# Weight transfers of the second half issued by GpSimd's queue in place of the sync queue, in a hybrid mLSTM and MoBA layer on 8 cores

## The chip, the cores and the metric

The kernel runs as one program on the 8 cores of one Trainium2 chip. Cores 0 to 3 are one die, cores 4 to 7 the other. The metric is the time of the slowest core in microseconds, the median of several executions. Lower is better. All data are float32, and nothing moves between cores: every core reads its own streams from HBM.

## What is computed

One decoder layer on x of 256 tokens by 2048 features, cut from the reference:

```python
xn = rms_norm(x, norm_mix)
qa, ka, va, oa, if_pre, qb, kb, vb, gates = split(xn @ w_in)
h_a = rms_norm(mlstm(qa, ka, va, if_pre)) * sigmoid(oa)      # 4 heads
h_b = causal softmax attention(rms_norm(qb), rms_norm(kb), vb)  # 8 heads, ALiBi; one block of 256
merged = sigmoid(g_A) * (h_a @ w_branch_a) + sigmoid(g_B) * (h_b @ w_branch_b)
x = x + merged @ w_out
hn = rms_norm(x, norm_mlp)
x = x + square(relu(hn @ w_up)) @ w_down
```

The weights are w_in (2048 by 10248), w_branch_a and w_branch_b (1024 by 2048 each), w_out (2048 by 2048), w_up (2048 by 8192) and w_down (8192 by 2048).

## The kernel before

**Tiling.** A group of two cores owns 64 tokens. Each core of a group works out everything for these tokens up to the last product, and then half of the output columns. So each core reads nearly all weights: 208 chunks of 128 partitions by 2048 floats (1.05 MB each), in the order in which the tensor engine uses them. Chunks 0 to 95 are the front (`w_front`: the projections, then `wb` and `wa`, the two branch products, chunks 80 to 87 and 88 to 95). Chunks 96 to 207 are the back (`w_back`: `out` 96 to 111, `up` 112 to 175, `down` 176 to 207).

**Ring.** The chunks go through `ring`, 14 slots in SBUF; chunk c lies in slot c mod 14. From chunk 4 to chunk 197 two chunks make one unit and are one transfer of 2.1 MB; the first 4 chunks and the last 10 (from chunk 198) are transfers of one chunk, and chunk 207 is cut into 4 transfers. So at most 7 units are under way or in use.

**What orders it.** There is no planner; each engine has its instructions in an order written out by hand, and waits on semaphores. The sync engine (SP) issues every transfer (lines 309 to 327). Before the unit that ends with chunk c + n - 1 it waits until `used`, which the tensor engine raises by one at its last matmul on a chunk, is at least c + n - 14, that is, until the slots are free. The transfer raises `landed[slot]` by 16. The tensor engine's `chunk(c)` (line 783) waits for `landed[slot] >= 16 * landings(c)`; `landings` (line 108) counts the units that have gone through that slot up to this one. The matmuls on the chunks are those of `own_rows` (line 798): in the profile 16 records per unit of two chunks (4 matmuls of 512 columns for each chunk, each recorded as two).

**GpSimd** (POOL, from line 335) issues no transfer before the change. It makes an identity matrix and then the inverse root mean squares, each two small instructions (lines 346 and 347) behind a wait: the last two are `h_inv`, which follows the `va` product (used 80), and `x2_inv`, which follows the sum that the tensor engine spreads at line 1061, after the first 8 chunks of `up` (used 120). ScalarE waits for `x2_inv` before its first relu (line 542); the squares of this relu are turned by the tensor engine (line 830) after the next 4 chunks.

**Round chunk 96** the tensor engine does `wb`, a turn of the mLSTM rows, `wa`, a turn of `merged` (which waits for VectorE's gating and ScalarE's copy), and then `out`, with the input x added at lines 1042 and 1043.

Of the kernel before, what the change touches and what calls it, by code (L numbers as in the profile page):

```python
# [25 lines left out]
P = 128  # L26
# [30 lines left out]
CHUNK = 2048  # L57
LAST_PART = CHUNK // 4
RING = 14
# [4 lines left out]
FIRST, _at = {}, 0  # L64
# [3 lines left out]
N_CHUNKS = _at  # L68
N_FRONT = FIRST["out"]
# [4 lines left out]
def cut_into_units():  # L74

    first, size = [], {}
    c = 0
    while c < N_CHUNKS:
        slot, at = c % RING, 0
        for n in LAP:  # L80
            if at <= slot < at + n:
                break
            at += n
        n = at + n - slot
        if c < HEAD or c >= SINGLE:
            n = 1
        for end in LAST:
            if c + n > end > c:
                n = end - c
        first.append(c)  # L90
        size[c] = n
        c += n
    return first, size


UNITS, UNIT_SIZE = cut_into_units()
UNIT_OF = {c: u for u in UNITS for c in range(u, u + UNIT_SIZE[u])}
# [5 lines left out]
def length_of(first, last):  # L103

    return sum(P * (CHUNK * UNIT_SIZE[u] + GAP) for u in UNITS if first <= u < last)


def landings(c):

    return sum(1 for u in UNITS if u <= UNIT_OF[c] and u % RING == UNIT_OF[c] % RING)  # L110


END = {name: FIRST[name] + n for name, n in SIZES}
# [19 lines left out]
def build_program():  # L133
# [3 lines left out]
    w_front = nc.dram_tensor("w_front", [length_of(0, N_FRONT)], F32, kind="ExternalInput").ap()  # L137
    w_back = nc.dram_tensor("w_back", [length_of(N_FRONT, N_CHUNKS)], F32, kind="ExternalInput").ap()
    out = nc.dram_tensor("out_part", [P, N], F32, kind="ExternalOutput").ap()

    with ExitStack() as ctx:
        def sb(name, shape):
            return ctx.enter_context(nc.sbuf_tensor(name, shape, F32))

        def sem(name):
            return ctx.enter_context(nc.semaphore(name))
# [6 lines left out]
        ring = sb("ring", [P, RING, CHUNK])  # L153
# [106 lines left out]

        rstd_own = rstd[:, M:M + 1]
        landed = [sem(f"landed{i}") for i in range(RING)]
        tail_landed = [sem(f"tail_landed{i}") for i in range(4)]
        x_landed = [sem(f"x_landed{i}") for i in range(4)]
        small_landed, stored = sem("small_landed"), sem("stored")
# [2 lines left out]
        used = sem("used")  # L268
# [37 lines left out]

        @block.sync
        def _(sp):
            for c in range(N_CHUNKS):
                if c < 4:  # L310

                    sp.dma_start(x_rows[:, M * N * c:M * N * c + M * N], x_in[c]).then_inc(x_landed[c], 16)  # L312
                if c == 0:
                    sp.dma_start(small[:, :], small_in).then_inc(small_landed, 16)
                if c in UNIT_SIZE:
                    n = UNIT_SIZE[c]
                    if c + n > RING:
                        sp.wait_ge(used, c + n - RING)
                    w, at = (w_front, length_of(0, c)) if c < N_FRONT else (w_back, length_of(N_FRONT, c))
                    src = w[at:at + length_of(c, c + 1)].rearrange("(p n) -> p n", p=P)[:, 0:CHUNK * n]  # L320
                    if c < N_CHUNKS - 1:
                        sp.dma_start(ring[:, c % RING:c % RING + n, :].rearrange("p s n -> p (s n)"),  # L322
                                     src).then_inc(landed[c % RING], 16)
                if c == N_CHUNKS - 1:
                    for i in range(4):
                        a = LAST_PART * i
                        sp.dma_start(ring[:, c % RING, a:a + LAST_PART], src[:, a:a + LAST_PART]).then_inc(tail_landed[i], 16)
            for i in range(2):
                a = N // 2 * i
                sp.wait_ge(out_made, i + 1)  # L330
                sp.dma_start(out[:, a:a + N // 2], o_rows[:, a:a + N // 2]).then_inc(stored, 16)
            sp.wait_ge(stored, 32)

        @block.gpsimd
        def _(pool):
            steps = [0]

            def link(ins):

                steps[0] += 1  # L340
                ins.then_inc(pool_step, 1)
                pool.wait_ge(pool_step, steps[0])

            def inverse_rms(r, ss, count):

                link(pool.tensor_scalar(ss, ss, 1.0 / count, EPS, ALU.mult, ALU.add))
                return pool.tensor_tensor(r, ss, half_pow[:, 0:r.shape[-1]], ALU.pow)

            link(pool.memset(ident[:, :], 0.0))
            pool.affine_select(out=ident[:, :], in_=ident[:, :], compare_op=ALU.not_equal, fill=1.0, base=0,  # L350
                               pattern=[[-1, P]], channel_multiplier=1).then_inc(ident_made, 1)
            link(pool.memset(half_pow[:, :], -0.5))

            pool.wait_ge(ss_kept, 1)
            inverse_rms(rstd[:, :], x_ss[:, :], D).then_inc(rstd_made, 1)
            pool.wait_ge(rstd_made, 1)
            def key_factors(n):
                pool.wait_ge(k_squared, n + 1)
                r = k_r[:, n, :, :]
                link(inverse_rms(r.rearrange("p m h -> p (m h)"), k_ss[:, n, :, :].rearrange("p m h -> p (m h)"), DH))  # L360
                pool.tensor_tensor(r, r, rstd[:, 0:M].unsqueeze(2).to_broadcast([P, M, 4]), ALU.mult).then_inc(k_inv, 1)

            key_factors(0)
            pool.wait_ge(q_squared, 1)
            link(inverse_rms(q_r[:, :], q_ss[:, :], DH))
            pool.tensor_tensor(q_r[:, :], q_r[:, :], rstd_own.to_broadcast([P, JB]), ALU.mult).then_inc(q_inv, 1)
            key_factors(1)
            pool.wait_ge(h_squared, 1)
            inverse_rms(h_r[:, :], h_ss[:, :], DV).then_inc(h_inv, 1)
            pool.wait_ge(x2_sum_kept, 1)  # L370
            inverse_rms(x2_r[:, :], x2_sum[:, :], D).then_inc(x2_inv, 1)

        @block.scalar
        def _(act):
# [405 lines left out]
        def _(pe):  # L780
            def chunk(c):

                pe.wait_ge(landed[UNIT_OF[c] % RING], 16 * landings(c))
                return ring[:, c % RING, :]

            def own_rows(c0, chunks, tiles, width, feat, dst, first=0, last=None, ready=None, more=False):
# [42 lines left out]
            def turn(bank, i, src):  # L829
                return pe.transpose(ps[:, bank, P * i:P * i + P], src, ident[:, :])  # L830
# [25 lines left out]
            for m in range(M):  # L856
                last = pe.matmul(ps[:, 1, P * m:P * m + P], pos_wide[:, m, :], ident[:, :], start=True, stop=True)
# [16 lines left out]
            for r in range(4):  # L874
                for x_part in (xh, xl):
                    for q in range(P // IFW):
                        k = 4 * q + r
                        last = pe.matmul(ps[IFW * q:IFW * q + IFW, 5, 0:S], w_if[:, k, :], x_part[:, k, :].bitcast(F32),
                                         start=r == 0 and x_part is xh, stop=r == 3 and x_part is xl)
# [5 lines left out]
            for m in range(M):  # L885
                last = pe.matmul(ps[:, 5, 256 + IF * m:256 + IF * m + IF], if_part[:, P * m:P * m + P], if_sum[:, :], start=True, stop=True)
# [9 lines left out]
            for i in range(M):  # L896
                last = pe.matmul(ps[:, 5, 96:96 + NA], upto_own[:, i, :, :], lf[:, i, :], start=i == 0, stop=i == M - 1)
            last.then_inc(cum_made, 1)
            pe.wait_ge(q_scaled, 1)
            for j in range(JB):  # L900
                last = turn(4, j, qb_rows[:, DH * j:DH * j + DH])
# [13 lines left out]
            for j in range(JA):  # L915
                for m in range(M):
                    last = pe.matmul(ps[:, 5, S * j + P * m:S * j + P * m + P], a_wide[:, m, j, :], ident[:, :], start=True,
                                     stop=True)
# [7 lines left out]
            for j in range(JA):  # L926
                last = turn(1, j, qa_rows[:, DK * j:DK * j + DK])
# [3 lines left out]
            for j in range(JB):  # L931
                for h in range(HALVES):
                    last = pe.matmul(ps[T * h:T * h + T, 2 + j // 2, S * (j % 2):S * (j % 2) + S],  # L933
                                     qbT[:, j, T * h:T * h + T], kbT[:, JB * h + j, :], start=True, stop=True)
# [4 lines left out]
            for h in range(NA):  # L939
                for m in range(M):  # L940
                    last = turn(4 + h // 2, 2 * (h % 2) + m, ka_rows[:, m, DK * h:DK * h + DK])
            last.then_inc(ka_turned, 1)
            pe.wait_ge(p_scaled, 1)
            for m in range(M):
                for j in range(JB):
                    last = turn(2 + m, j, prob[:, j, P * m:P * m + P])
# [4 lines left out]
            for j in range(JA):  # L951
                for h in range(HALVES):
                    last = pe.matmul(ps[T * h:T * h + T, 4, S * j:S * j + S], qaT[:, j, T * h:T * h + T], kaT[:, JA * h + j, :],
                                     start=True, stop=True)
# [34 lines left out]
            for m in range(M):  # L989
                for j in range(JA):  # L990
                    last = turn(5, JA * m + j, decay[:, j, P * m:P * m + P])
# [10 lines left out]
            for j in range(JB):  # L1002
                last = turn(5, j, hb_rows[:, DH * j:DH * j + DH])
# [10 lines left out]
            for c in range(4):  # L1014
                last = turn(5, c, ha_rows[:, P * c:P * c + P])
# [69 lines left out]
            for t in range(2):  # L1085
                for q in range(2):
                    pe.wait_ge(tail_landed[2 * t + q], 16)
                    for h in range(HALVES):
                        a, z = LAST_PART * (2 * t + q) + N // 2 * h, N // 2 * q
                        last = pe.matmul(ps[T * h:T * h + T, 6 + q, z:z + N // 2], up_feat(UP_TILES - 2 + t, h),  # L1090
                                         ring[:, (N_CHUNKS - 1) % RING, a:a + N // 2], start=t == 0, stop=t == 1)
# [90 lines left out]
```

## Time and profile before

| | us |
|---|---|
| median of 3 executions | 659.62 (659.56 to 659.96) |
| the profiled execution | 659.69 |
| its span, first to last instruction, slowest core (core 4) | 658.1 |
| spans of the other cores | 656.3 to 657.8 |
| TensorE matmuls busy | 521.5 (79%) |
| VectorE, ScalarE, GpSimd busy | 95.0, 90.4, 8.9 |
| bytes moved by transfers | 220.99 MB, mean 336 GB/s |

The profile is of one execution and its slowest core. Times inside it count from the start of the span; 1.6 us of the execution lie around the span. "PEclk" is the clock granted to TensorE as a share of 2.4 GHz, "DMA share" the mean busy share of the core's 16 DMA engines. A row "x <- y" in the waits says that x waited for y.

### The profile page before, as it was taken

Reading aid. Unit: us, or ns where it says so; the run is one execution under the profiler, and the core shown is the slowest. Engines: PE = TensorE matmul, PEld = TensorE weight load, DVE = VectorE, ACT = ScalarE, POOL = GpSimd, SP = SyncE. Lnnn points to the kernel's source line nnn. Section 1 sums busy time; section 2 is a strip of 40 time slices with the busy share of each in tenths; the row PEclk is TensorE's granted clock in tenths of the full one; section 3 lists DMA queues with packets and bytes.
Section 4 is the critical chain, followed back from the end, with each engine's and each line's share of the span. In section 5 each row is a group of like instructions: output and inputs, shape, how many; then the busy total and the mean of one; then the engine's idle time right before and its main releaser. Section 6 shows DMA issues by size and latency. Waiting matters only on the chain.

```text
span 658.1 us, 6781 instructions; the slowest of 8 cores (656.3 to 658.1 us)
## 1 busy us (share of the span) xinstructions
PE 521.5 (79%) x2714; PEld 261.4 (40%) x2714; DVE 95.0 (14%) x182; ACT 90.4 (14%) x194; POOL 8.9 (1%) x22
## 2 busy tenths in 40 slices
PE   6999999997998989776786865776677576777675
PEld 4765846842957657322222322222222122222122
DVE  4823314350301001000000000000000000000000
ACT  3644325341202011000000000000000000000000
POOL 0010010000000000000000000000000000000000
PEclk8999999999999989989898899889888989888899
DMA  8999999999999999999999999999999999999995
GB/s 245 341 334 338 339 344 332 342 339 342 338 348 338 342 345 341 346 345 346 337 345 345 344 345 343 345 341 342 352 340 350 342 347 342 347 344 341 343 341 183
DMA packets 17454, 220.99 MB, mean 336 GB/s; under 512 B 1936, under 2 KB 2320, under 8 KB 3344
## 3 DMA queue, kind: packets, MB, share of 16 engines
q1 hardware_dynamic: 17424, 220.57, 98.0%
q8 instruction: 22, 0.36, 0.2%
q14 instruction: 8, 0.07, 0.0%
HBM read 220.30 MB, written 0.26 MB: 335 GB/s over the span
## 4 chain that ended last, share of the span: by engine, by line
DMA 74%; PE 21%; SPq 3%; issue 1%; DVE 1%; ACT 0%; DVEq 0%; ACTq 0%
DMA ring<-w_back 46%; DMA ring<-w_front 28%; PE ps L798 12%; SPq L322 2%; PE ps L809 2%; PE ps L812 2%; PE ps L813 2%; PE ps L966 1%; PE ps L967 1%; PE ps L968 1%; PE ps L830 1%; DVE w_parts L560 0%; SPq L312 0%; PE ps L933 0%; PE ps L1090 0%
## 5 line engine op out<-in xcount | busy, mean ns | idle before, releaser
L798 PE MATMUL ps<-ring,late 128*64 128x512 f32 x512 | 128.4, 646 | 59.5 <-DMA ring<-w_back 59.5
L798 PE MATMUL ps<-ring,y 128*64 128x128 f32 (+2 forms) x632 | 92.5, 445 | 28.4 <-DMA ring<-w_back 28.4
L798 PE MATMUL ps<-ring,xT_own 128*64 128x512 f32 (+1 forms) x448 | 94.0, 572 | 9.4 <-DMA ring<-w_front 9.3
L798 PEld LDWEIGHTS ps<-ring,late 128*64 128x64 f32 x512 | 43.8, 147 | 137.8 <-issue 137.8
L798 PE MATMUL ps<-ring,x_rows 128*64 128x512 f32 x256 | 66.6, 667 | 27.8 <-DMA ring<-w_front 14.7
L798 PEld LDWEIGHTS ps<-ring,y 128*64 128x64 f32 x632 | 44.1, 142 | 75.7 <-issue 70.9
L798 PEld LDWEIGHTS ps<-ring,xT_own 128*64 128x64 f32 x448 | 33.4, 138 | 65.8 <-issue 63.3
L798 PEld LDWEIGHTS ps<-ring,x_rows 128*64 128x64 f32 x256 | 22.4, 152 | 68.9 <-issue 68.9
L809 PE MATMUL ps<-w_parts,xh 128*128 128x512 f32 x96 | 39.0, 407 | 7.0 <-DVE w_parts L560 7.0
L812 PE MATMUL ps<-w_parts,xh 128*128 128x512 f32 x96 | 38.3, 399 | 0.0
L813 PE MATMUL ps<-w_parts,xl 128*128 128x512 f32 x96 | 38.2, 398 | 0.0
L560 DVE TENSOR_TENSOR w_parts<-ring,w_parts 128x512 fp32r<-128x512 f32 x48 | 31.7, 689 | 34.7 <-ACT w_parts L415 34.7
L415 ACT ACTIVATE w_parts<-ring 128x512 fp32r<-128x512 f32 x48 | 28.5, 628 | 34.8 <-DMA ring<-w_front 17.4
L542 ACT ACTIVATE late<-ps,x_r 128x512 f32<-128x512 f32 x8 | 5.5, 687 | 186.4 <-PE ps L798 166.0
L809 PEld LDWEIGHTS ps<-w_parts,xh 128*128 128x128 f32 x96 | 18.5, 193 | 11.9 <-issue 8.2
L813 PEld LDWEIGHTS ps<-w_parts,xl 128*128 128x128 f32 x96 | 18.6, 194 | 4.0
L812 PEld LDWEIGHTS ps<-w_parts,xh 128*128 128x128 f32 x96 | 18.6, 194 | 3.7
L966 PE MATMUL ps<-pT_hi,xn_hi 128*128 128x256 f32 x64 | 18.3, 286 | 0.0
L770 DVE COPY y<-ps 128x512 f32<-128x512 f32 x8 | 5.5, 692 | 88.5 <-PE ps L830 88.5
L967 PE MATMUL ps<-pT_lo,xn_hi 128*128 128x256 f32 x64 | 18.1, 283 | 0.0
L968 PE MATMUL ps<-pT_hi,xn_lo 128*128 128x256 f32 x64 | 18.1, 283 | 0.0
L768 DVE TENSOR_TENSOR late<-late 128x512 f32<-128x512 f32 x8 | 5.5, 692 | 86.1 <-ACT late L542 86.1
(163 smaller groups left out, 280.8 us busy)
## 6 DMA issues: line engine op xcount, KB each, us to landing
ring<-w_back SPq DMA_DIRECT2D x51, 2048.0 KB, 38.8
ring<-w_front SPq DMA_DIRECT2D x46, 2048.0 KB, 34.4
ring<-w_back SPq DMA_DIRECT2D x9, 1024.0 KB, 37.5
ring<-w_front SPq DMA_DIRECT2D x4, 1024.0 KB, 15.0
x_rows<-x_rows_in SPq DMA_DIRECT2D x4, 512.0 KB, 11.7
ring<-w_back SPq DMA_DIRECT2D x4, 256.0 KB, 26.9
out_part<-early SPq DMA_DIRECT2D x2, 128.0 KB, 1.8
small<-small_in SPq DMA_DIRECT2D x1, 92.5 KB, 4.9
```

Of the source, the lines that this page charges most:

```text
L322: sp.dma_start(ring[:, c % RING:c % RING + n, :].rearrange("p s n -> p (s n)"), src).then_inc(landed[c % RING], 16)
L415: act.activation(w_parts[:, 0, n % SPLIT_SLOTS, :], ring[:, c % RING, a:a + N], ACT.Copy).then_inc(hi_made, 1)
L542: act.activation(relu[:, b % 2, :], ps[:, 2 + b % 2, :], ACT.Relu, scale=x2_r[:, 0:1]).then_inc(relu_made, 1)
L560: dve.tensor_tensor(w_parts[:, 1, n % SPLIT_SLOTS, :], ring[:, (FIRST[stage] + k // 4) % RING, a:a + N], w_parts[:, 0, n % SPLIT_SLOTS, :] ...
L798: done = pe.matmul(dst(h), feat(k, h), w[:, a:a + width], start=k == 0, stop=k == k_end - 1 and not more)
L809: done = pe.matmul(ps[:, bank + m, :], xh[:, k, tokens], w_hi, start=k == 0, stop=False)
L812: pe.matmul(ps[:, bank + m, :], xh[:, k, tokens], w_lo, start=False, stop=False)
L813: done = pe.matmul(ps[:, bank + m, :], xl[:, k, tokens], w_hi, start=False, stop=k == KT - 1)
L830: return pe.transpose(ps[:, bank, P * i:P * i + P], src, ident[:, :])
L966: pe.matmul(y_sum, xn_hi[:, a:a + P], weights_hi(m), start=m == 0, stop=False)
L967: pe.matmul(y_sum, xn_hi[:, a:a + P], weights_lo(m), start=False, stop=False)
L968: last = pe.matmul(y_sum, xn_lo[:, a:a + P], weights_hi(m), start=False, stop=m == M - 1)
```

## The change

The sync engine now issues the front alone. GpSimd issues every unit of the back, behind the same waits on `used`, in two stretches of its program: chunks 96 to 133 ahead of `x2_inv`, and the rest behind it. The back's transfers raise semaphores of their own, `back_landed`, and `landings` counts front and back apart. The four transfers of the last chunk go to GpSimd too. The output's two transfers stay with the sync engine.

```diff
 def landings(c):
-    return sum(1 for u in UNITS if u <= UNIT_OF[c] and u % RING == UNIT_OF[c] % RING)
+    return sum(1 for u in UNITS if u <= UNIT_OF[c] and u % RING == UNIT_OF[c] % RING and (u < N_FRONT) == (c < N_FRONT))
...
+        back_landed = [sem(f"back_landed{i}") for i in range(RING)]
...
         @block.sync
         def _(sp):
-            for c in range(N_CHUNKS):
+            for c in range(N_FRONT):
...
                     if c + n > RING:
                         sp.wait_ge(used, c + n - RING)
-                    w, at = (w_front, length_of(0, c)) if c < N_FRONT else (w_back, length_of(N_FRONT, c))
-                    src = w[at:at + length_of(c, c + 1)].rearrange("(p n) -> p n", p=P)[:, 0:CHUNK * n]
-                    if c < N_CHUNKS - 1:
-                        sp.dma_start(ring[:, c % RING:c % RING + n, :].rearrange("p s n -> p (s n)"),
-                                     src).then_inc(landed[c % RING], 16)
...
+                    at = length_of(0, c)
+                    src = w_front[at:at + length_of(c, c + 1)].rearrange("(p n) -> p n", p=P)[:, 0:CHUNK * n]
+                    sp.dma_start(ring[:, c % RING:c % RING + n, :].rearrange("p s n -> p (s n)"),
+                                 src).then_inc(landed[c % RING], 16)
...
             inverse_rms(h_r[:, :], h_ss[:, :], DV).then_inc(h_inv, 1)
+            def load_back(first, last):
+                for c in range(first, last):
+                    if c in UNIT_SIZE:
+                        n = UNIT_SIZE[c]
+                        pool.wait_ge(used, c + n - RING)
+                        at = length_of(N_FRONT, c)
+                        src = w_back[at:at + length_of(c, c + 1)].rearrange("(p n) -> p n", p=P)[:, 0:CHUNK * n]
+                        if c < N_CHUNKS - 1:
+                            pool.dma_start(ring[:, c % RING:c % RING + n, :].rearrange("p s n -> p (s n)"),
+                                           src).then_inc(back_landed[c % RING], 16)
+                    if c == N_CHUNKS - 1:
+                        for i in range(4):
+                            a = LAST_PART * i
+                            pool.dma_start(ring[:, c % RING, a:a + LAST_PART], src[:, a:a + LAST_PART]).then_inc(tail_landed[i], 16)
+            load_back(N_FRONT, FIRST["up"] + 22)
             pool.wait_ge(x2_sum_kept, 1)
             inverse_rms(x2_r[:, :], x2_sum[:, :], D).then_inc(x2_inv, 1)
+            load_back(FIRST["up"] + 22, N_CHUNKS)
...
-                pe.wait_ge(landed[UNIT_OF[c] % RING], 16 * landings(c))
+                pe.wait_ge((landed if c < N_FRONT else back_landed)[UNIT_OF[c] % RING], 16 * landings(c))
```

## Rows read from the trace of the kernel before

**Rows 1.** The page: DMA busy tenths and GB/s in 40 slices of the span.

```profile
DMA  8999999999999999999999999999999999999995
GB/s 245 341 334 338 339 344 332 342 339 342 338 348 338 342 345 341 346 345 346 337 345 345 344 345 343 345 341 342 352 340 350 342 347 342 347 344 341 343 341 183
```

**Rows 2.** The page: the chain that ended last, by engine.

```profile
DMA 74%; PE 21%; SPq 3%; issue 1%; DVE 1%; ACT 0%; DVEq 0%; ACTq 0%
```

**Rows 3.** Waits: who waited for what, us in total, times, longest.

```profile
PEld ps L798 <- issue: 341.0, 620, 4.0
...
PE ps L798 <- DMA ring<-w_back: 98.8, 54, 3.1
...
PE ps L798 <- DMA ring<-w_front: 24.1, 13, 2.6
```

**Rows 4.** Windows: length, busy PE, PEld, DVE, ACT, POOL, then PEclk, DMA share, GB/s.

```profile
20.00:240.00 220.00, 208.11 (x1334) 133.35 (x1334) 60.78 (x112) 69.12 (x151) 6.56 (x11) 0.99 1.00 340
...
278.70:311.30 32.60, 20.51 (x86) 7.10 (x86) 3.36 (x5) 0.00 (x0) 0.00 (x0) 0.94 1.00 345
311.30:348.00 36.70, 28.00 (x114) 10.01 (x115) 2.07 (x3) 1.92 (x4) 0.00 (x0) 0.91 1.00 344
...
390.00:600.00 210.00, 143.81 (x576) 50.46 (x576) 11.07 (x16) 5.37 (x8) 0.00 (x0) 0.93 1.00 344
600.00:651.70 51.70, 36.83 (x146) 11.93 (x147) 0.00 (x0) 0.00 (x0) 0.00 (x0) 0.93 0.95 328
```

**Rows 5.** The page, DMA issues: count, KB each, median us from issue to landing.

```profile
ring<-w_back SPq DMA_DIRECT2D x51, 2048.0 KB, 38.8
...
out_part<-early SPq DMA_DIRECT2D x2, 128.0 KB, 1.8
```

**Rows 6.** Timeline, SP and PE round the first back transfer: start, us, [idle before].

```profile
278.65 0.33 SPq L322 DMA_DIRECT2D ring<-w_back  x1
...
281.12 3.65 PE L798 MATMUL ps<-ring,x_rows 128*64 128x512 f32 x16 [2.54 <-DMA ring<-w_front]
...
311.29 5.08 PE L798 MATMUL ps<-ring,x_rows 128*64 128x512 f32 x16 [2.58 <-DMA ring<-w_front]
...
317.90 3.65 PE L798 MATMUL ps<-ring,x_rows 128*64 128x512 f32 x16 [0.94 <-ACT x_rows L532]
...
347.95 5.35 PE L798 MATMUL ps<-ring,x_rows 128*64 128x512 f32 x16 [2.17 <-DMA ring<-w_back]
```

**Rows 7.** Timeline, PE: the last whole chunk.

```profile
651.66 1.94 PE L798 MATMUL ps<-ring,y 128*64 128x512 f32 x8 [1.19 <-DMA ring<-w_back]
```

**Rows 8.** Line 322, its back transfers: issue time in ns, min, median, max.

```profile
L322 SPq DMA_DIRECT2D ring<-w_back x60: 327/328/9547, 278.7 to 618.9; - x60
```

**Rows 9.** Timeline of GpSimd's last instructions and what follows them.

```profile
269.06 0.70 POOL L347 TENSOR_TENSOR h_r<-h_ss,half_pow 128x2 f32<-128x2 f32 x1
...
389.17 0.55 POOL L347 TENSOR_TENSOR x_r<-x_sum,half_pow 128x1 f32<-128x1 f32 x1
...
389.87 0.69 ACT L542 ACTIVATE late<-ps,x_r 128x512 f32<-128x512 f32 x1 [20.36 <-POOL x_r L347]
...
400.85 0.66 PE L830 MATMUL ps<-ident,late 128*128 128x128 f32 x4
```

**Rows 10.** DMA queues between 278.7 and 390 us: packets, MB, share.

```profile
q1 hardware_dynamic: 2619, 38.18, 99.7%
q8 instruction: 3, 0.05, 0.2%
```

**Rows 11.** Timeline, PE near the start.

```profile
12.20 0.76 PE L809 MATMUL ps<-w_parts,xh 128*128 128x512 f32 x1 [4.52 <-DVE w_parts L560]
```

**Rows 12.** Windows near the start, columns as in rows 4.

```profile
12.20:17.00 4.80, 4.80 (x11) 3.77 (x12) 4.41 (x15) 0.62 (x2) 0.00 (x0) 0.50 0.98 309
18.20:21.00 2.80, 2.80 (x15) 2.25 (x14) 2.53 (x10) 2.47 (x6) 0.00 (x0) 1.00 1.00 342
```

More of the change, by code:

```diff
@@ L318, in _ @@
                         sp.wait_ge(used, c + n - RING)
-                    w, at = (w_front, length_of(0, c)) if c < N_FRONT else (w_back, length_of(N_FRONT, c))
-                    src = w[at:at + length_of(c, c + 1)].rearrange("(p n) -> p n", p=P)[:, 0:CHUNK * n]
-                    if c < N_CHUNKS - 1:
-                        sp.dma_start(ring[:, c % RING:c % RING + n, :].rearrange("p s n -> p (s n)"),
-                                     src).then_inc(landed[c % RING], 16)
[L324 to L327, printed above, removed]
+                    at = length_of(0, c)
+                    src = w_front[at:at + length_of(c, c + 1)].rearrange("(p n) -> p n", p=P)[:, 0:CHUNK * n]
+                    sp.dma_start(ring[:, c % RING:c % RING + n, :].rearrange("p s n -> p (s n)"),
+                                 src).then_inc(landed[c % RING], 16)
             for i in range(2):
```

## The prediction

> **What bounds the kernel now.** I read the page from the DMA lines down. The 16 DMA engines are nine tenths busy or more in every slice but the first and last, at 332 to 352 GB/s [rows 1], and the chain that ended last is 74% DMA and 21% PE [rows 2]. The waits say the same from the tensor engine's side: it waits for back weights 54 times, 98.8 us in all and never over 3.1 us [rows 3]. The windows give a DMA share of 1.00 at 340, 345, 344 and 344 GB/s from 20 to 600 us, and 0.95 at 328 GB/s in the last 51.7 us [rows 4]. So the kernel is a stream of weights that never pauses; the ring is full of requests, each landing 38.8 us after its issue [rows 5]. What the change can cost or bring is a pause in this stream, or another rate of it. Any other wait has cover.
>
> The rate: chunk 94 reaches the tensor engine at 311.29 and chunk 206 at 651.66 [rows 6, 7]. Chunks 96 to 206 are 111, so a chunk takes 340.4 / 111 = 3.07 us and a unit of two 6.1 us. This agrees with 2.1 MB at 344 GB/s.
>
> **The change part by part.**
>
> *The sync engine's issues.* 60 back issues and the last chunk's four leave SP. Most take 0.33 us [rows 8] beside a transfer time of 6.1 us. Removed, they bring nothing, as the stream has 38.8 us of requests ahead of it. The longest of them takes 9.55 us: near the end SP is held up while it issues. This is seen on the chain (SPq 3% [rows 2]), but the DMA engines stay at 0.95 there [rows 4] and the chunks go on landing. I value it at 0; if all of the missing 5% came from it, it would be worth 0.05 * 51.7 = 2.6 us, which is the bound below nothing. More of that 5% is the run-out of the engines after their last packet, so I keep 0.
>
> *GpSimd's issues.* No row shows a transfer issued by GpSimd. From below the price is SP's 0.33 us [rows 8]; the nearest GpSimd rows are its small operations of 0.70 and 0.55 us [rows 9]; from above, SP's held-up issue of 9.55 us. Only an issue that takes over 6.1 us each time would slow the stream, as only then is the 38.8 us lead used up. I take 0.7 us, the nearest row, and that costs nothing in the steady part.
>
> *What the issues are queued behind.* The first back unit waits for `used` 84, which SP got at 278.65 [rows 6]. GpSimd's `h_inv` ends at 269.06 + 0.70 = 269.76 [rows 9], 8.9 us earlier. The second place is `x2_inv`. It now stands behind the unit 132, which waits for `used` 120, the very chunk after which the sum is formed. So `x_r` is later by one issue at most (0.33 to 0.7 us). It ends at 389.72, the relu starts at 389.87, and the turn that needs its square is at 400.85 [rows 9]; between lie two VectorE and ScalarE operations of 0.69 us, which leaves over 8 us. Cost 0; even a 6 us issue would be hidden.
>
> *The semaphores.* The waits of the tensor engine stay one per chunk, for the same transfers. The added 14 semaphores cost nothing in the loop.
>
> *The handover.* Here is the one cost. At 278.65 the sync queue still has its backlog: the rest of unit 84 and units 86 to 94. They would land by 311.29, so this is 32.6 us of work. In the kernel before, the back's first unit stands behind it in the same queue. Now it stands in another queue. That a second queue isn't held behind the first's backlog is seen in the instruction packets: q8 gets its 3 packets between 278.7 and 390 us while q1 is 99.7% busy [rows 10], and no wait of PE's weight loads on "issue" passes 4.0 us [rows 3], though q1's backlog is 38.8 us. So I expect the two queues to share the engines. With equal shares, in steps of 6.1 us per unit, and 1.4 us from issue to first bytes (1.8 us for the 128 KB output [rows 5] less 0.13 MB / 344 GB/s = 0.4):
>
> - Unit 84 lands at 282.2 instead of 281.1, and then each front unit takes 12.2 us: 86 at 294.4, 88 at 306.6, 90 at 318.8, 92 at 331.0, 94 at 343.2.
> - The tensor engine idles for about 8 us ahead of each of these. Its clock: after an idle stretch of 4.52 us [rows 11] it was granted 0.50, the 1.2 GHz level, for 4.8 us, 11 matmuls at 0.44 us each, and then 1.00, the 2.4 GHz level [rows 12]. I take the low level for the 16 matmuls of these units: 7.0 us in place of 3.65 [rows 6].
> - Back units 96 to 106 need 6 * 6.1 = 36.6 us. Each is issued when a front unit has been used. The total is conserved: 278.65 + 32.6 + 36.6 = 347.9. Unit 106 reached the tensor engine at 347.95 before as well [rows 6].
> - But then unit 108 is due, and it waits for `used` 96: 343.2 + 7.0 = 350.2, and its first bytes flow at 351.6. Before, it was issued at 316.4. So the stream stands still for 351.6 - 347.9 = 3.7 us.
>
> *After the handover* units 96 to 106 lie ready and the tensor engine works them off at 3.65 us each. The chain of `merged` takes 317.90 - (311.29 + 5.08) = 1.5 us [rows 6]. Unit 110 is issued at 350.2 + 1.5 + 3.65 = 355.4, first bytes 356.8, while 108 flows until 351.6 + 6.1 = 357.7: covered by 0.9 us. At 5.35 us per unit, as in one of these rows, it would miss by 0.8 us. From 112 on the issues come every 3.65 to 5.4 us against 6.1, so the lead grows back, and nothing later is lost or regained.
>
> Sum: 659.69 (profiled execution; the median is 659.62) + 3.7 = 663.4; from the median 663.3. The forecast's own bounds: at full clock 94 is used at 346.9, which gives 0.4 us; with the back served ahead of the front, 94 lands at 347.9 at the latest, which gives 7.0 + 1.4 = 8.4 us at most. That needs the back queue never empty, and it must wait for `used` each time; so about 6 us, with the 0.8 us above. Its own range is 660.5 to 666.
>
> The Trainium skill (DMA: Bandwidth & Descriptors, Queues, rings and completion order) says that each DMA engine goes round-robin between the queue rows that have work, and changes row at packet boundaries. By that rule the queues share, and the sum would be the one above; the q8 packets agree, but no row has two queues of weight traffic.
>
> **The rivals.**
>
> *The handover is hidden (no change, 659.6).* If the sync queue keeps most of the engines' time, the front lands as before, by 311.3 us, 108 is issued by 316.4 and there is no pause. The same comes out at equal shares if the clock stays at 1.00 (0.4 us). For it: the granted clock is 0.94 in this stretch with idle gaps of 2.5 us [rows 4, 6]. Against it: the 0.50 after 4.52 us, and gaps of 8 us here.
>
> *The GpSimd stream is slower throughout (676).* Its mechanism is one DMA engine that lags: a unit is usable when its last engine is done, so that engine's rate is the stream's, and the place is the whole back. The price decides from the first 0.3% on, 1 us in 340. The slowest stretch after the start, 328 GB/s against 344 [rows 4], is a measure of an uneven one: 340.4 * (344 / 328 - 1) = 16.6 us. Against it: nothing in the rows says that a queue has its own rate. The Trainium skill (DMA: Bandwidth & Descriptors, Latency and other measured facts) reports engines 7 and 15 as usually slower and offers GpSimd's descriptor rings in SBUF as its best guess; no run here shows that yet.
>
> *The stream is faster (654 to 658).* Issues no longer hold up near the end (2.6 us), or the rate rises to the page's best slices, 350 against 344 [rows 1]: 340.4 * (1 - 344 / 350) = 5.8 us. Against it: the DMA share is 1.00 already, and front and back differ by 1% only. The Trainium skill (DMA: Bandwidth & Descriptors, Issuing engines are not separate DMA queues) says that another issuing engine saves only the sequencer's issue time; that speaks for 0 here, and the trace agrees in that issue is hidden by 38.8 us.
>
> *The change doesn't act* only if the back's units were issued late anyway; they are not, as all waits on `used` are the same.
>
> **How the numbers follow.** Forecast 0.48, hidden 0.25, slower throughout 0.12, faster 0.15. A change of 0.2%, 1.3 us, is what a measurement here can tell from none. Of the forecast, 0.04 falls within it (nearly full clock). Slower: 0.44 + 0.12 and 0.02 of the hidden case's upper edge = 0.58. Same: 0.04 + 0.23 = 0.27. Faster 0.15. The range leaves out 0.08 below (a rate gain of over 2.6 us) and 0.10 above (a stream slowed by more than 1.7%, or 5.8 us): 657 to 669.
>
> **What would show it.** Right: two queues with weight traffic between 279 and 348 us; waits for front weights of about 8 us in place of 2.6; PEclk near 0.5 to 0.7 in 282 to 350; a dip of the DMA share to nothing for 3 to 4 us round 348; six ready units worked off without waits; then 344 GB/s again, and chunk 206 at about 655.4. Wrong: no long front waits (the sync queue keeps its share); a rate other than 344 between 390 and 600 us; issue-to-landing under 10 us there, which would mean that GpSimd's issue holds the stream; a relu at 389.87 that comes over 8 us late; or a changed time around the span.

## The result, and the profile after

The changed kernel takes 663.50 us, median of 4 runs (662.05 to 664.41), against 659.59 us (658.88 to 659.96). The ratio is 1.0049, 95% interval 1.0025 to 1.0073: slower by 3.2 us at the ratio, by 3.9 us at the medians. The forecast was 663.3 us. The profiled execution took 662.72 us, its span is 661.2 us, and its slowest core is core 3.

The page of the changed kernel, the lines that answer to [rows 1, 2, 5]: DMA busy tenths and GB/s in 40 slices, the queues, the chain, two kinds of issues.

```profile
DMA  8999999999999999999979999999999999999996
GB/s 248 340 341 338 343 337 342 340 337 347 343 344 339 340 344 348 341 344 337 342 268 336 323 350 334 346 350 341 345 343 343 349 334 339 345 348 344 341 334 223
...
q0 software_dynamic: 8960, 117.44, 51.7%
q1 hardware_dynamic: 8208, 103.12, 45.9%
...
DMA 62%; PE 32%; another core or an unknown queue 3%; SPq 1%; issue 1%; DVE 1%; ACT 0%; ACTq 0%; DVEq 0%; POOLq 0%
...
ring<-w_back POOLq DMA_DIRECT2D x51, 2048.0 KB, 37.7
```

One slice stands out, the 21st (331 to 347 us): 268 GB/s, where every slice of [rows 1] after the first and before the last had 332 or more. Two slices behind it are a little low (323, 334). The rest is as before. The back's transfers are on a queue of their own and land 37.7 us after issue, against 38.8 [rows 5].

The waits of the tensor engine, changed kernel, core 3:

```profile
PE ps L813 <- DMA ring<-w_back: 78.9, 39, 4.2
...
PE ps L813 <- DMA ring<-w_front: 45.2, 13, 6.5
```

The waits for the front are still 13, but 45.2 us in place of 24.1, and the longest 6.5 in place of 2.6 [rows 3]. The waits for the back fell from 54 to 39: for a while the units lie ready.

The timeline of the changed kernel, core 3, round the handover: start, us, engine, operation, and the idle time before it.

```profile
277.49 0.74 POOL L376 DMA_DIRECT2D ring<-w_back  x1 [9.50 <-PE ps L813]
...
279.22 3.65 PE L813 MATMUL ps<-ring,x_rows 128*64 128x512 f32 x16 [2.36 <-DMA ring<-w_front]
288.02 5.54 PE L813 MATMUL ps<-ring,x_rows 128*64 128x512 f32 x16 [5.15 <-DMA ring<-w_front]
...
300.52 6.11 PE L813 MATMUL ps<-ring,x_rows 128*64 128x512 f32 x16 [6.37 <-DMA ring<-w_front]
313.13 6.63 PE L813 MATMUL ps<-ring,x_rows 128*64 128x512 f32 x16 [6.49 <-DMA ring<-w_front]
325.94 5.35 PE L813 MATMUL ps<-ring,x_rows 128*64 128x512 f32 x16 [6.18 <-DMA ring<-w_front]
337.76 6.27 PE L813 MATMUL ps<-ring,x_rows 128*64 128x512 f32 x16 [6.46 <-DMA ring<-w_front]
...
344.58 0.53 POOL L376 DMA_DIRECT2D ring<-w_back  x1 [12.20 <-PE ps L813]
```

The front's last units come every 11.8 to 12.8 us instead of every 6.1. The last of them, 94, was at the tensor engine at 311.29 before [rows 6] and comes at 337.76 now. Unit 108 is issued when it has been used, at 344.58. The windows of the same core show what the stream does meanwhile (length, busy PE with count, PEclk, DMA share, GB/s):

```profile
311.30:340.00 28.70, 14.23 (x38) 0.68 0.99 343
340.00:342.00 2.00, 2.00 (x6) 0.50 0.94 328
342.00:344.00 2.00, 2.00 (x9) 0.73 0.50 205
344.00:346.00 2.00, 1.06 (x8) 1.00 0.10 41
346.00:348.00 2.00, 2.00 (x12) 1.00 0.47 139
348.00:350.00 2.00, 2.00 (x12) 1.00 1.00 360
390.00:600.00 210.00, 146.29 (x602) 0.93 1.00 343
```

Between 342 and 348 us the DMA engines are 0.50, 0.10 and 0.47 busy. That is 2 * (0.50 + 0.90 + 0.53) = 3.9 us of standstill. The rate from 311 to 340 us and from 390 to 600 us is 343 GB/s, as it was [rows 4].

### The profile page after: what moved, and what is told of

It is laid out like the page before. It is cut to its first block, busy times and chain, and to the rows that moved or that the text cites. A ratio compares the mean times of both kernels' runs of the same rounds, so it can differ in the third digit from the quotient of the medians.

```text
span 661.2 us, 6781 instructions; the slowest of 8 cores (655.5 to 661.2 us)
## 1 busy us (share of the span) xinstructions
PE 521.6 (79%) x2714; PEld 260.4 (39%) x2714; DVE 94.8 (14%) x182; ACT 90.4 (14%) x194; POOL 43.0 (7%) x86
## 4 chain that ended last, share of the span: by engine, by line
DMA 62%; PE 32%; another core or an unknown queue 3%; SPq 1%; issue 1%; DVE 1%; ACT 0%; ACTq 0%; DVEq 0%; POOLq 0%
DMA ring<-w_back 35%; DMA ring<-w_front 27%; PE ps L813 20%; PE ps L824 2%; PE ps L828 2%; PE ps L827 2%; PE ps L981 1%; PE ps L983 1%; PE ps L982 1%; SPq L322 1%; PE ps L845 1%; SPq L313 0%; DVE w_parts L575 0%; PE ps L948 0%
## 5 line engine op out<-in xcount | busy, mean ns | idle before, releaser
L813 PE MATMUL ps<-ring,x_rows 128*64 128x512 f32 x256 | 69.2, 695 | 38.6 <-DMA ring<-w_front 36.7
L376 POOL DMA_DIRECT2D ring<-w_back x60 | 32.0, 533 | 317.7 <-PE ps L813 317.7
## 6 DMA issues: line engine op xcount, KB each, us to landing
ring<-w_back POOLq DMA_DIRECT2D x51, 2048.0 KB, 37.7
```

The costliest lines, as they stand in the source:

```text
L376: pool.dma_start(ring[:, c % RING:c % RING + n, :].rearrange("p s n -> p (s n)"), src).then_inc(back_landed[c % RING], 16)
L813: done = pe.matmul(dst(h), feat(k, h), w[:, a:a + width], start=k == 0, stop=k == k_end - 1 and not more)
```

## The experiments

Theory A is that of the prediction: the loss is one pause in the stream at the handover. A full backlog in one queue is served beside later units in the other; the backlog's last unit, which frees the slots for the next request, lands late, and by then all later requests have been served too. Theory B: GpSimd's stream costs something per unit. Theory C: two queues side by side are slower in themselves. Theory D: the new semaphores. In all variants that follow, a unit goes to GpSimd where `on_pool(c)` holds, to the sync engine elsewhere, and both use the same few lines. A result is a ratio to the kernel before, timed in the same round on the same chip, with its 95% interval; the rounds were on three different chips.

```diff
+def on_pool(c):
+    return c >= N_FRONT              # the changed kernel; this line is what the variants change
...
-                if c in UNIT_SIZE:
+                if c in UNIT_SIZE and not on_pool(c):
+                    load(sp, landed, c)
...
+                    if c in UNIT_SIZE and on_pool(c):
+                        load(pool, back_landed, c)
```

**The semaphores alone.** The sync engine issues all, by `load(sp, back_landed if on_pool(c) else landed, c)`; GpSimd issues nothing.

> The back's transfers raise the semaphores of their own, but the sync engine issues them all, in its one queue. Theories A and B: no change, 659.6. Theory D (the new semaphores and their waits cost the time): 663.5.

Measured: 1.0004 (0.9979 to 1.0030). The interval leaves out the changed kernel's 1.0049, so theory D falls as its cause.

**The handover made gradual.**

```diff
-    return c >= N_FRONT
+    return c >= N_FRONT + 12 or c >= N_FRONT and UNITS.index(c) % 2 == 1
```

> From unit 96 to unit 106 every other unit goes to GpSimd, the others to the sync queue; from unit 108 on GpSimd issues all. So GpSimd carries 106 of the 112 back chunks' worth but 6, and when it takes over for good the sync queue's backlog is three units interleaved with three of its own, in the order of use. Theory A (the loss is a pause at the handover, because a full backlog in one queue is served beside later units in the other): front waits stay near 3 us, no pause near 350 us, 659.6 to 660.5. Theory B (GpSimd's stream is slower or costs something throughout): all but 6 of the back chunks are on it, so nearly the whole loss stays, 663 to 663.5.

Measured: 1.0003 (0.9975 to 1.0032). The same kernel once more:

> The gradual handover (units 96 to 106 alternate, then GpSimd alone) once more, as its interval was 0.3% wide to either side. Theory A: 0.999 to 1.001. Rival (half of the changed kernel's loss belongs to GpSimd's stream): 1.0025.

Measured: 0.9994 (0.9961 to 1.0027). GpSimd still issues all back chunks but six, and both comparisons sit at 1. Windows of the second, core 5 (columns as above):

```profile
311.30:340.00 28.70, 20.00 (x66) 0.76 1.00 338
338.00:356.00 18.00, 14.98 (x58) 0.81 1.01 341
390.00:600.00 210.00, 144.63 (x580) 0.93 1.00 344
```

The stream doesn't pause. The backlogs are now mixed in the order of use, and the front's last unit is at the tensor engine at 320.7 to 323.4 us in the eight cores, where the changed kernel had it at 334.3 to 337.8. The granted clock is low here too, 0.76 from 311 to 340 us in core 5 (0.61 to 0.70 in the changed kernel's cores), and costs nothing that can be measured. In this kernel the eight cores move 337 to 351 GB/s between 338 and 356 us; in the changed one they move 279 to 345. The queue is GpSimd's nearly all the way, the rate is 344 GB/s, so theory B falls as the cause of the whole 3.9 us; a part of up to 0.3% is left by the two intervals. Theory C (two queues side by side) is tested over the units 96 to 106 alone here, and over a longer stretch below.

**The same split for good.** `return c >= N_FRONT and UNITS.index(c) % 2 == 1`

> From chunk 96 to the end every other unit is issued by GpSimd, the others by the sync engine, so two queues carry weights all the time. Theory A (pause at the handover only): both backlogs are equal and in the order of use, no pause, 659.3 to 660.3. Theory B (GpSimd's stream costs something per unit): half of the units, +2, 661.5. Theory C (two queues with weights side by side are slower in themselves): a lower GB/s than 344 between 390 and 600 us and a loss over all 340 us, 663 or more.

Measured: 1.0085 (1.0052 to 1.0118); the medians, 663.12 and 658.25 us, give 1.0074. It is a miss for theory A, and more than the changed kernel's loss. Its windows, core 4, the slowest:

```profile
640.00:644.00 4.00, 2.69 (x12) 0.81 0.99 335
644.00:648.00 4.00, 1.90 (x10) 0.81 0.83 281
648.00:652.00 4.00, 4.00 (x12) 0.55 0.26 99
652.00:656.00 4.00, 4.00 (x17) 0.81 0.01 2
656.00:662.50 6.50, 3.89 (x24) 0.80 0.12 40
```

and its timeline, tensor engine, the end:

```profile
641.32 4.43 PE L816 MATMUL ps<-ring,y 128*64 128x512 f32 x16 [1.47 <-DMA ring<-w_back]
647.85 9.95 PE L816 MATMUL ps<-ring,y 128*64 128x512 f32 x32 [2.10 <-DMA ring<-w_back]
657.58 2.31 PE L1108 MATMUL ps<-ring,y 128*64 128x256 f32 x16
```

The stream has no pause and ends early (1% busy from 652 us on), but the tensor engine works on without a wait from 647.85. The last four whole chunks are taken up at once, 32 records in 9.95 us, where in the kernel before the last whole chunk stood alone, 8 records in 1.94 us [rows 7]. With two queues the chunks seem to land in pairs: cores 0 and 1 take the last ones up 16 records at a time, the others 32 or 48. And in core 4 they run at a granted clock of 0.55 to 0.81. The products on the last chunk begin there at 657.58 us, in the seven other cores of this execution at 651.5 to 654.0, in the kernel before at 651.6 to 653.4. So in seven cores the landing in groups cost next to nothing, and in the one whose clock fell to 0.55 some 4 us; no kernel here separates the two. This is another loss than the one in question. To tell whether it sits in the tail, the next kernel alternates up to chunk 183 and gives the rest to GpSimd.

```diff
-    return c >= N_FRONT and UNITS.index(c) % 2 == 1
+    return c >= 184 or c >= N_FRONT and UNITS.index(c) % 2 == 1
```

> Every other unit of the back on GpSimd up to chunk 183, all from 184 on GpSimd. The kernel that alternated to the very end lost 0.85% though its stream had no pause and ended early; theory A2: units landed in pairs, and so the last four chunks were still to be computed when the last bytes came, at a granted clock of 0.55 to 0.81. Then with the last chunks in one queue the loss goes: ratio 0.999 to 1.002. Rival (alternating costs something all along, as by the lower clock): the loss stays, 1.006 to 1.009.

Measured: 1.0008 (0.9997 to 1.0019). The loss is gone, so it was the tail's. And two weight queues side by side over 88 chunks cost 0.2% at most, so theory C falls as well. GpSimd issues 68 of the 112 back chunks here, which leaves little of theory B.

**Two handovers.** `return N_FRONT <= c < 140`

> Front by the sync engine, chunks 96 to 139 by GpSimd, chunk 140 to the end by the sync engine again: two handovers, and 44 of the 112 back chunks on GpSimd. Theory A: each handover has its pause of 3 to 4 us in the slowest core, 665.5 to 668. Theory B (per unit on GpSimd): 44/112 of 3.9 us, 661.1.

Measured: 1.0062 (1.0039 to 1.0086), 4.1 us: well above theory B's 1.5 us, and under the 5.9 us that two full pauses were to cost at least, so theory A's sum missed. The timeline of the tensor engine, core 2, the slowest, shows the second handover, with the same pattern:

```profile
415.62 5.31 PE L816 MATMUL ps<-ring,late 128*64 128x512 f32 x16 [3.15 <-DMA ring<-w_back]
425.41 5.35 PE L816 MATMUL ps<-ring,late 128*64 128x512 f32 x16 [4.48 <-DMA ring<-w_back]
437.73 6.19 PE L816 MATMUL ps<-ring,late 128*64 128x512 f32 x16 [6.38 <-DMA ring<-w_back]
...
474.30 4.98 PE L816 MATMUL ps<-ring,late 128*64 128x512 f32 x16 [6.32 <-DMA ring<-w_back]
479.80 16.06 PE L816 MATMUL ps<-ring,late 128*64 128x512 f32 x64
```

but a shorter pause: in the same core

```profile
474.00:478.00 4.00, 3.70 (x12) 0.62 1.03 360
478.00:482.00 4.00, 4.00 (x21) 1.00 0.58 205
482.00:486.00 4.00, 4.00 (x20) 0.92 0.93 311
```

That is 4 * (0.42 + 0.07) = 2.0 us, and core 4 of the same execution has next to none (0.96 and 1.00 in these windows). So a handover has no fixed price. Core 1 has the lowest rate at the first handover (273 GB/s from 338 to 356 us) and moves 329 GB/s at the second (470 to 492 us); core 2 moves 287 and 305. The slowest core is one that lost something at both, not twice the worst. And the second handover goes from GpSimd back to the sync engine: the pattern doesn't need GpSimd's queue to be the one that takes over.

**The handover later**, in the middle of the `up` products. `return c >= 140`

> The sync engine issues up to chunk 139, GpSimd from 140 on: the handover lies inside the up products, with no merge or turn chain of its own at its end, and GpSimd carries 68 of 112 back chunks. Theory A: waits of 6 to 7 us for the last six sync units from about 416 us on, a pause before 490 us, ratio 1.003 to 1.006. Rival (the loss needs the dependent chain of the merge at chunk 96): 1.000 to 1.002.

Measured: 1.0028 (1.0005 to 1.0051). It needs no merge chain: the same waits of over 6 us come before the last sync units here (core 1: at 434.55, 447.23, 459.55 and 471.78 us), and between 470 and 492 us the eight cores move 271 to 337 GB/s. The size is just under the range expected, and the interval reaches into the rival's range, so it is the trace that decides here and not the time.

**No sharing at all.** GpSimd waits for the front's last unit before it issues its first.

```diff
+            pool.wait_ge(landed[UNIT_OF[N_FRONT - 1] % RING], 16 * landings(N_FRONT - 1))
             load_back(N_FRONT, FIRST["up"] + 22)
```

> The changed kernel, but GpSimd waits for the last front unit (94) to land before it issues its first. So the two queues never carry weights together, and there must be a pause of a known kind: GpSimd's issue of 0.53 and first bytes after 1.4 us, then six units at once. Theory A: front waits are 2.6 us as before, no low clock, the stream stands still for 2 to 3 us, after 311 us; ratio 1.003 to 1.005. Rival (sharing itself costs rate, not the pause): no sharing, ratio 1.000 to 1.002.

Measured: 1.0102 (1.0087 to 1.0117), 6.7 us: the pause was there, as theory A says, but more than twice as long. And the rival falls: without sharing the loss is larger, not gone. Timeline of GpSimd and windows, core 4:

```profile
310.29 3.37 POOL L320 DMA_DIRECT2D ring<-w_back  x6 [40.38 <-DMA ring<-w_front]
```

```profile
300.00:304.00 4.00, 1.64 (x10) 1.00 0.99 328
304.00:308.00 4.00, 3.37 (x16) 1.00 0.57 229
308.00:312.00 4.00, 2.25 (x12) 1.00 0.02 8
312.00:316.00 4.00, 1.99 (x12) 1.00 0.93 279
```

GpSimd issues at 310.29, but the engines run dry from 304 us on: 4 * (0.43 + 0.98 + 0.07) = 5.9 us. It has two parts. The 16 engines don't finish their backlog together: by windows of 1 us their share falls from 0.74 at 304 us to 0.08 at 308 and to nothing from 309 on, which is 2.6 us of standstill before the last one is done. Then it takes from 309 to 312 us until bytes flow again: the tensor engine takes up unit 94 at 309.75, GpSimd issues at 310.29, and the first bytes follow 1.7 us later. I had priced issue and first bytes, 2 us, and left the first part out.

**The tensor engine kept busy.** The changed kernel, with unread matmuls into a free bank ahead of chunks 86, 88, 90, 92 and 94:

```diff
             def chunk(c):
+                if c in (86, 88, 90, 92, 94):
+                    for _ in range(12):      # 12, then 6, then 8
+                        pe.matmul(ps[:, 2, :], ident[:, :], y_all[:, 0:N], start=True, stop=True)
```

> The changed kernel, with 12 matmuls of 128 x 512 on data that lies still, into a free PSUM bank, ahead of the tensor engine's wait for each of the chunks 86, 88, 90, 92 and 94: work that nobody reads, so that the engine isn't idle while it waits for the slowly landing front. Theory A with the low clock as part of its price: the granted clock in this stretch goes to 1.00, unit 94 takes 3.65 us in place of 6.3, unit 108 is issued 2.6 us sooner, and the pause shrinks by that: ratio 1.001 to 1.003 of the kernel before. Rival (the clock plays no part, the pause comes from the queues alone): same ratio as the changed kernel, 1.005.

Measured: 1.0239 (1.0226 to 1.0252). The filler was sized wrongly. Timeline, core 0:

```profile
340.48 10.57 PE L803 MATMUL ps<-y,ident 128*128 128x512 f32 x24
350.98 3.65 PE L819 MATMUL ps<-ring,x_rows 128*64 128x512 f32 x16
```

The twelve are 24 records in 10.57 us at the full clock, and hold up the unit themselves: 94 has been used at 354.6 instead of 344.0, 10.6 us later, and the loss grew by 12.5 us (2.39% less 0.49% of 659.6). (The two times of use are those of one core each.) It is a useful miss: a delay of the use of unit 94 comes back in the total nearly one for one, as theory A needs. With 6:

> As the kernel with 12 unread matmuls ahead of the front's last five units, but with 6. Twelve took 10.6 us, over the gap they were to fill, so the tensor engine itself held up the use of unit 94 to 354.6 us and the loss was 2.4%. Six take 5.3 us, less than the gap of 6.2 us. Theory A with the low clock as part of its price: unit 94 is computed in 3.65 us instead of 6.3, unit 108 is issued 2.6 us sooner, and the ratio falls to 1.001 to 1.003. Rival (the clock plays no part): 1.005, as the changed kernel.

Measured: 1.0017 (0.9993 to 1.0041); unit 94 took 5.26 us in core 6, 3.65 us in four other cores and 4.98 to 5.35 us in the rest. With 8:

> With 6 unread matmuls the tensor engine still idled 1.6 to 3.5 us ahead of the front's last units, unit 94 still took 5.26 us, and the interval (0.9993 to 1.0041) overlaps the changed kernel's. With 8 they take 7.0 us; with 3.65 us for the unit that is 10.7 of the 12.2 us between two units. Theory A with the clock in its price: granted clock 0.95 or more from 311 to 340 us, unit 94 in 3.65 us, ratio 1.000 to 1.003. Rival (the clock plays no part): 1.005.

Measured: 1.0011 (0.9987 to 1.0035). Window and timeline, core 1:

```profile
311.30:340.00 28.70, 25.71 (x79) 1.00 0.99 344
```

```profile
329.70 7.13 PE L803 MATMUL ps<-y,ident 128*128 128x512 f32 x16
338.48 3.65 PE L819 MATMUL ps<-ring,x_rows 128*64 128x512 f32 x16 [1.64 <-DMA ring<-w_front]
```

Unit 94 now takes 3.65 us in all eight cores, at a granted clock of 1.00 where the changed kernel had 0.61 to 0.70. The front's last units still come every 12 us. But unit 108 isn't issued 2.6 us sooner, as was expected. From GpSimd's first back issue it takes 61.5 to 66.2 us in the eight cores, 63.8 in the mean; in the changed kernel 60.7 to 67.1, 63.0 in the mean; with 6 matmuls 61.3 to 66.7, 63.9 in the mean. What unit 94 gains in its work it loses by coming later, 59.6 us after that first issue in place of 56.9 in the mean. Why it comes later is open. A pause is left too: from 300 to 380 us the worst core moves 320 GB/s in the changed kernel, 328 with 6 matmuls and 332 with 8, and the mean of the eight is 335, 337 and 338, against 344 in the kernel before. At 344 GB/s that is 80 * (1 - 320 / 344) = 5.6 us behind for the worst core, and 2.8 us with 8 matmuls.

The changed kernel was also timed once more, in the round of the kernel with 12 matmuls:

> The changed kernel once more, beside the next three on the same chip, since the kernel before came to 658.3 in the last comparison and 659.6 in the first. Theory A and the others alike: 1.004 to 1.006 of the kernel before. Under 1.002 the loss itself is in doubt.

Measured: 1.0054 (1.0032 to 1.0075). Two estimates of the changed kernel (1.0049, 1.0054) and two of the busy one (1.0017, 1.0011), timed on another chip than the second of these, differ by some 0.37%, 2.5 us. The intervals of the pairs overlap by 0.03 to 0.16%. So that the unread matmuls take away a part of the loss is likely, and the size is rough; that they do it through the clock and an earlier release of unit 94 isn't shown, as the traces have no earlier issue of unit 108 in the mean.

## Why the prediction was right, and where its steps were off

*What bounds the kernel, and the steady stream.* Right. The rate is 343 GB/s from 390 to 600 us against 344 [rows 4]. GpSimd's issues took 0.53 us each, between SP's 0.33 and the 0.7 that I took, and cost nothing. The four last ones took 0.54 us instead of SP's held-up 2.4 to 2.7, and no gain from that is to be seen. Most of the 5% missing in the last stretch was the run-out, as the prediction had it: in the kernel before the share is 0.98 from 640 to 648 us and 0.49 in the last 3.7 us.

*The order on GpSimd.* Right: `x2_inv` stands behind one issue (0.53 us at 395.39, then the small operation at 395.99), the relu follows at 397.04 and the turn that needs it at 402.42, with 3.9 us of slack left beyond the square at 397.83.

*Sharing.* Right, and nearly equal. Between 278.7 and 340 us core 3 moved 11.44 MB on GpSimd's queue and 9.50 MB on the sync queue. The Trainium skill (DMA: Bandwidth & Descriptors, Queues, rings and completion order) says that each DMA engine goes round-robin between the queue rows with work; this trace agrees, at 53.6% to 45.5% of the engines' time.

*When unit 94 lands.* Off. The forecast was 64.6 us after the first back issue (278.65 to 343.2); it was at the tensor engine after 60.3 us (277.49 to 337.76). Unit 84 wasn't slowed at all (279.22), unit 86 came 8.8 us after it instead of 12.2, and only the later ones had the full period. The tensor engine idled 5.2 to 6.5 us ahead of each, not 8; the prediction's own 12.2 us less 7.0 us of work is 5.2.

*When the stream runs dry.* Off, by about as much and the same way. I took 69.3 us after the first issue (347.9). From that issue to the pause core 3 moved 22.5 MB, which is 65.4 us at 344 GB/s: 12.6 MB of the back, six units, and 9.9 MB of the front, 28.8 us, where I had counted 32.6. The term that failed is the backlog: I counted it to the landing of its last unit, which is the last engine's time. The kernel without sharing shows most of the difference: the engines begin to stand still some 5 us ahead of the last landing, 2.6 us of standstill in all.

*From the use of unit 94 to the next bytes.* Short. Between the end of the work on unit 94 and the issue of unit 108 lay 0.55 us, which the sum left out, and the engines were busy again from 347.0 us on (0.17 from 346.5 to 347.0), some 2.2 us after the issue at 344.58, where I had 1.4.

So for core 3, counted from its first back issue: 60.3 + 6.3 + 0.55 + 2.2 = 69.3 us until bytes flow, less 65.4 us of work in the queues, is 3.9 us. The forecast had 73.0 less 69.3, 3.7 us. That the pauses agree is in part luck: the errors cancel.

*The clock.* The level was right in kind: PEclk 0.68 from 311 to 340 us, and units of 5.35 to 6.63 us where I had taken 7.0, the low level throughout. Its price is open. The sum at full clock gave 0.4 us; the kernels that came near to it, with 8 and 6 unread matmuls, measured 0.7 and 1.1 us (1.0011 and 1.0017). But the way there, an earlier issue of unit 108, isn't in their traces, and the gradual handover ran at 0.76 without a loss. So a clock of 0.76 cost nothing by itself there; whether and how much the low clock adds to a late landing isn't shown.

*One core for all.* The sum is that of one core. In the changed kernel's profile the cores move, between 338 and 356 us, 310, 345, 325, 279, 285, 330, 324 and 317 GB/s where the kernel before moved 340 to 349. At 344.5 GB/s that is 18 * (1 - 279 / 344.5) = 3.4 us for core 3 and nothing for core 1, 1.6 us in the mean. The metric takes the worst of eight, and a sum for one core without a spread came out near that worst one, which is luck again. Why the cores differ at the same handover is open. That a neighbour takes up the bandwidth is possible (cores 1, 2 and 5 moved 426, 410 and 401 GB/s between 344 and 348 us, core 3 only 90), but no kernel here was made to show it.

*After the pause.* Right: the tensor engine worked from 345.56 to over 395 us without a wait for weights, and then fell back into the old rhythm; nothing was regained. Chunk 206 was at the tensor engine at 654.80, for 655.4 forecast.

*The rivals.* "Hidden" is nearly what the busy kernels with 6 and 8 matmuls measured, but not the changed one. "Slower throughout" and "faster" had no sign in the rates, and the gradual handover excludes both beyond 0.4%. The Trainium skill (DMA: Bandwidth & Descriptors, Latency and other measured facts) reports engines 7 and 15 as usually slower, with GpSimd's descriptor rings as its best guess. No such lag shows in the rate here, 343 GB/s on GpSimd's queue from 390 to 600 us; the rows here don't tell single engines apart.

## What to carry to other kernels

Moving transfers from one queue to another costs nothing per transfer here that can be measured, and the seam is what costs: behind a full backlog the next queue's requests are served beside it, so the oldest request lands last. Let the two queues alternate for nearly one lap of the ring (six units here) before the old one stops; that took the loss from 0.5% to none that could be measured. And don't end a stream on two queues: the last chunks then come in groups, and more work stands after the last byte.

## What the runs showed of the hardware that was not expected

With a backlog of some 33 us, the 16 DMA engines end it some 5 us apart: busy share 0.57 from 304 to 308 us and 0.02 from 308 to 312 us, round the last landing, in one core, 0.52 to 0.71 and 0.02 to 0.33 in all eight. A wait for a transfer at the end of a backlog cost 5.9 us of stream there, 2.6 us of them before the last engine was done.

An fp32 matmul of 128 by 512 with 128 columns of weights took 0.88 us at the 2.4 GHz level, 24 records for twelve. The matmuls on the chunks, with 64 columns of weights for one half of a bank, come every 0.46 us (3.65 us for the 8 of a unit), so a filler of the same moving size costs twice as much as one of them.
